# The samples' attention as eight units among the heads' segments, and gated outputs written in place

## The chip, the core and the metric

The kernel runs on one core of a Trainium2 chip. The metric is the device time of one execution in microseconds (us), lower is better. The engines are named as the profile names them: PE is TensorE (PEld its weight loads), DVE VectorE, ACT ScalarE, POOL GpSimd, SP SyncE, which here issues nearly all DMAs (SPq). Each engine works through its own instructions in the order in which they were written, and waits on semaphores.

## What is computed

One layer of a hybrid encoder over a prompt of 1024 tokens and 8 samples of 16 new tokens each, with 256 cached tokens per sample. Half of the heads attend to selected keys, half run a gated delta rule:

```python
h = _rmsnorm(x, norm_w)
q_a, k_a, v_a, z_a, q_i, k_i, w_i, qkv_b, z_b, a_b, b_b = _split_proj(h @ w_in)
# A: 8 query heads on 2 key heads; top-k keys per query, softmax with an ALiBi penalty
o_a = _dsa_attention(q_a, q_i, w_i * IDX_SCALE, k_all, v_all, ki_all, P) * silu(z_a)
# B: 8 heads of a gated delta rule, after a causal convolution of width 4
o_b, s_new = _gated_delta(q_b, k_b, v_b, g, beta, delta_state, min(CHUNK, T))
o_b = _rmsnorm(o_b, gnorm_w) * silu(z_b)
y = x + concat(o_a, o_b) @ w_out          # then a final RMSNorm
```

For the samples, the keys are the 256 cached ones and the sample's 16 new ones (272 in all).

## The kernel before

Six stages follow each other, each a block of its own with a meeting of all engines at its end. `normalise_inputs` and `project_and_select` (until 1735 us of the trace) compute the projection into `proj_scratch` in device memory and the masks of the selected keys. `prepare_heads` (to 1762 us) loads the prompt's keys and values for both key heads (`kT`, `vN`), builds constants on POOL, which then raises `built` (line 799), and computes the gates on DVE. `run_heads` (to 2599 us) does the prompt's attention and the delta rule. `attend_samples` (to 2677 us) does the samples' attention. `project_out` multiplies the outputs of all heads, which the stages before left in `mix_scratch`, by `w_out`.

`run_heads` goes through nine segments, h = 0 to 8. Segment h holds the attention of prompt head h (steps `A_...`, eight tiles of 128 queries), the block solve of delta head h (`D_...`), the turning of the next head's rows (`N_...`) and the recurrence of delta head h-1 with the samples' part of it (`E_...`, `P_...`). Segment 8 holds the last recurrence alone. `segment_order` (line 886) gives every step a position between 0 and 83, sorts them, and each engine emits its part of every step in that one order. So an instruction that must wait holds up everything behind it on its engine, whichever head it belongs to. Bank 6 of PSUM is shared by all turnings (`N_turn`, `A_turn_p`): PE fills it, ACT empties it, and PE may not fill it again before. Bank 4 holds the logits, bank 7 the attention's outputs.

SP issues the loads and stores of a segment in the order of the loop at line 1133; `load_y` (line 1083), `load_qa` (1090), `load_za` (1094) and `store_mixa` (1116) are among them. The gated outputs go to `mixA` and `mixB`, are stored from there, and `za` and `zb` only hold the gates; ACT uses `mixB` as scratch for squares as well (line 1302).

`attend_samples` (line 1712) loads the whole cache, builds its own tables on POOL (`rsel`, `row`, `pcol`, `bval`) and DVE, and works through eight units, one for each key head and pair of samples: four turnings of cached keys (line 1799), the logits with the mask and two products of 64 query rows by 272 keys (1811, 1814), bias, maximum and exponential (1894 to 1897, 1859), three turnings (1833), twelve value products (1846), the scaling (1917), one turning (1822) and the gating (1904).

Of the kernel before, what the change touches and what calls it, by code (L numbers as in the profile page):

```python
# [12 lines left out]
P = 128  # L13
# [689 lines left out]
def prepare_heads(nc, io, scratch, keep, ident, done_with):  # L703

    with ExitStack() as ctx:
# [16 lines left out]
        dist = sbt("dist", [P, SEQ], mybir.dt.int32)  # L722
        loaded, tabled, built, stepped, acted, turned, moved, stored = map(
# [8 lines left out]
        with nc.Block() as block:  # L732
            @block.sync
            def _(sp):
# [4 lines left out]
                sp.dma_start(K["kT"][:, :, :], proj[C_K:C_V, 0:SEQ].rearrange("(n p) t -> p n t", p=P)).then_inc(loaded, 16)  # L739
# [13 lines left out]
                sp.wait_ge(loaded, 16 * 8)  # L753

            @block.gpsimd
            def _(pool):
# [40 lines left out]
                for at in (0, 2 * P):  # L797
                    chain(pool.memset(K["mask"][0:CHUNK, at + CHUNK:at + P], OUT_MASK))
                pool.sem_inc(built, 1)
# [23 lines left out]
            def _(act):  # L823
# [13 lines left out]
                for t in range(NT):  # L837
                    last = nc.scalar.activation(K["vN"][:, t, :, :], kvN[:, t, 2:4, :], ACT.Copy)
                    last.then_inc(drained, 1)

            @block.vector
            def _(dve):
# [32 lines left out]
                chain(nc.vector.tensor_scalar(K["alibi"][:, :], K["alibi"][:, :], 2.0 ** (-8.0 / H) / SCALE, None, ALU.mult))  # L875
                dve.wait_ge(drained, NT)
# [9 lines left out]
def segment_order(h):  # L886
# [7 lines left out]
    if h < H:  # L894
# [22 lines left out]
        track += spread(score(0), 3, 9) + spread(attend(0) + attend(1) + attend(2), 10, 36)  # L917
        track += spread(sum([attend(t) for t in range(3, NT)], []) + [("A_turn_o", NT - 1)], 37, 83)
# [3 lines left out]
    if h:  # L922
# [5 lines left out]
        track += spread(sample, 2, 13) + spread(states, 14, 47) + spread(FINISH, 49, 60)  # L928
    return [step for _, step in sorted(track, key=lambda item: item[0])]


QUADS = [(0, 4), (4, 8), (8, 9)]
# [8 lines left out]
def run_heads(nc, io, scratch, keep, ident, tails):  # L941

    with ExitStack() as ctx:
# [3 lines left out]
        def signal(name, per):  # L947
# [31 lines left out]
        mixB = sbt("mixB", [P, TOK])  # L979
        wq = sbt("wq", [P, DEC_B, 2, DEC_T])  # L980
        swq = sbt("swq", [P, 2, P])
        o_sq = mixB[:, :].rearrange("p (t c) -> p t c", t=TILES)
# [6 lines left out]
        mixA = sbt("mixA", [P, SEQ])  # L989
# [9 lines left out]
        tails_out = signal("tails_out", 1)  # L999

# [18 lines left out]
        PIECES = [(t, c) for t in range(NT) for c in range(0, (t + 1) * P, 512)]  # L1019
        lg_done, lg_ready, max_ready, bias_ready, exp_ready = (signal(n, k) for n, k in (  # L1020
            ("lg_done", len(PIECES)), ("lg_ready", len(PIECES)), ("max_ready", NT + 1), ("bias_ready", NT), ("exp_ready", NT)))
        pv_done, inv_ready, on_ready, on_turned, mixa_ready = (signal(n, NT) for n in ("pv_done", "inv_ready", "on_ready", "on_turned", "mixa_ready"))
# [11 lines left out]

        def piece(t, i):
            return PIECES.index((t, 512 * i))

# [14 lines left out]
        turn = {}  # L1052

        def number(order, h):
            for name, k in order:
                if name in ("N_tails", "N_turn", "A_turn_p", "A_turn_p2"):
                    turn[name, h + int(name[0] == "N"), k] = len(turn) + 1

        number(PREPARE, -1)
        for h in range(H):  # L1060
            number(segment_order(h), h)

        def last_turn(h, t):
            return turn["A_turn_p" if t < 4 else "A_turn_p2", h, t]

# [11 lines left out]
        with nc.Block() as block:  # L1077
            @block.sync
            def _(sp):
                for sig in (mixa_stored, mixb_stored, state_stored, sm_stored, tail_stored, y_loaded, qa_loaded, za_loaded, zb_loaded, s_loaded):  # L1080
                    sp.sem_inc(sig.sem, sig.per)
# [8 lines left out]
                def load_qa(h):  # L1090
                    wait_before(sp, lg_done, h, len(PIECES))
                    sp.dma_start(qa[:, :], proj[C_Q + h * P:C_Q + (h + 1) * P, 0:SEQ]).then_inc(qa_loaded.sem, 16)

                def load_za(h):
                    wait_before(sp, mixa_ready, h, NT)
                    sp.dma_start(za[:, :], proj[C_Z + h * P:C_Z + (h + 1) * P, 0:SEQ]).then_inc(za_loaded.sem, 16)

                def load_zb(h):
                    wait_before(sp, mixb_ready, h, 3)
# [16 lines left out]
                def store_mixa(h):  # L1116
                    wait(sp, mixa_ready, h, NT)
                    sp.dma_start(mix[h * P:(h + 1) * P, 0:SEQ], mixA[:, :]).then_inc(mixa_stored.sem, 16)
# [5 lines left out]
                def store_mixb(h):  # L1124
                    wait(sp, mixb_ready, h, 3)
                    sp.dma_start(mix[(H + h) * P:(H + h + 1) * P, :], mixB[:, :]).then_inc(mixb_stored.sem, 16)
# [3 lines left out]
                load_za(0)  # L1130
                load_state(0)
                store_tails(0)
                load_y(1)
                for h in range(H + 1):
# [5 lines left out]
                    if h + 1 < H:  # L1140
                        store_tails(h + 1)
                    if h:
                        store_state(h - 1)
                    if h + 2 < H:
# [3 lines left out]
                    if h + 1 < H:  # L1148
                        load_qa(h + 1)
                    if h < H:  # L1150
# [3 lines left out]
                for sig in (mixa_stored, mixb_stored, state_stored, sm_stored, tail_stored):  # L1154
# [66 lines left out]
            def _(act):  # L1221
                for sig in (tails_out, squares, rooted, qk_ready, decay_ready, last_ready, wt_ready, uw_ready, uw_sample,
                            o1_ready, sm_out, o_squares, o_rooted, exp_ready):
# [73 lines left out]
                def square(h, t):  # L1297

                    wait(act, o_ready, h, 1 if t == NT else t + 2)
                    if t == NT:  # L1300
                        wait_before(act, mixb_stored, h, 16)
                    do(o_sq[:, t, :], o[:, t, :], ACT.Square, accum_out=osq[:, 0, t:t + 1]).then_inc(o_squares.sem, 1)
# [10 lines left out]
                def p_out(h, t, q=0):  # L1313
                    k = min(4, t + 1 - q)
                    act.wait_ge(six_turned, turn["A_turn_p2" if q else "A_turn_p", h, t])
                    if q == 0:
                        if t >= 2:
                            wait(act, pv_done, h, t - 1)
                        else:
                            wait_before(act, pv_done, h, NT - 1 + t)  # L1320
                    copy(PT[t % 2][:, q:q + k, :], quad(6)[:, 0:k, :]).then_inc(six_out, 1)

                over_heads({
                    "N_tails": turn_tails, "N_turn": natural,
# [857 lines left out]
```

## Time and profile before

| | |
|---|---|
| median of 3 runs | 3116.71 us (3113.48 to 3119.02) |
| the profiled execution | 3113.04 us, its span 3111.3 us |
| PE busy | 2858.8 us (92%), 16235 instructions |
| DVE busy | 1440.3 us (46%) |
| ACT, POOL busy | 913.0 us (29%), 855.3 us (27%) |
| mean granted clock of PE | 0.948 of full |

A time in the rows is in us from the span's start. PE's busy time is that of pipelined instructions whose records overlap, so a share near 100% says that the queue was full, not that the array was. The clock of PE is granted at one of two levels, 2.4 GHz (1.00 in the rows) or 1.2 GHz (0.50). A time in square brackets is the time for which an engine stood idle before an instruction, with what ended it.

### The profile page before, as it was taken

How to read it: one execution, taken by the hardware profiler on the slowest of the kernel's cores; microseconds unless marked ns; L12 is line 12 of the kernel's file. 1: busy time of each engine (PE TensorE's matmuls, PEld its weight loads, DVE VectorE, ACT ScalarE, POOL GpSimd, SP SyncE). 2: the span in 40 equal slices, each digit the busy share in tenths (PEclk: the TensorE clock that was granted, in tenths of full speed). 3: DMA queues.
4: the chain of work that ended last, by engine and by line, in shares of the span. 5: the costliest groups of instructions: out<-in, count | busy, mean ns of one | idle time of the engine just before them, and what ended most of it. 6: DMA issues, size and time to landing. Idle time of an engine off the chain costs nothing. (4 is left out here: it accounts for less than half of the span.)

```text
span 3111.3 us, 43665 instructions
## 1 busy us (share of the span) xinstructions
PE 2858.8 (92%) x16235; PEld 2559.2 (82%) x16275; DVE 1440.3 (46%) x2799; ACT 913.0 (29%) x1846; POOL 855.3 (27%) x613
## 2 busy tenths in 40 slices
PE   4999999999999999999999489999999885799997
PEld 3899889889899898989999477778887773487876
DVE  7000010192186885757530166666776642325253
ACT  5111211232322323221211344444444431223221
POOL 6222112112112121212112233323243310255553
PEclk7999889999999998999999799999999995699999
DMA  3322212212222121212222412121111103446453
GB/s 124 78 78 77 64 56 63 63 54 64 59 59 67 54 65 44 83 49 76 60 65 69 141 47 67 51 74 60 50 63 52 50 30 81 164 150 233 171 188 129
DMA packets 249329, 254.38 MB, mean 82 GB/s; under 512 B 35896, under 2 KB 199264, under 8 KB 247888
## 3 DMA queue, kind: packets, MB, share of 16 engines
q1 hardware_dynamic: 237836, 208.43, 22.3%
q10 hardware_dynamic: 11360, 44.23, 3.5%
q8 instruction: 77, 1.26, 0.2%
q14 instruction: 56, 0.46, 0.0%
HBM read 190.11 MB, written 62.51 MB: 81 GB/s over the span
## 5 line engine op out<-in xcount | busy, mean ns | idle before, releaser
L492 PE MATMUL bank<-hH,wL 128*128 128x384 f32 (+1 forms) x2544 | 853.0, 335 | 14.6 <-POOL wL L338 14.6
L493 PE MATMUL bank<-hL,wH 128*128 128x384 f32 (+1 forms) x2544 | 851.5, 335 | 0.0
L494 PE MATMUL bank<-hH,wH 128*128 128x384 f32 (+1 forms) x2544 | 851.4, 335 | 0.0
L338 POOL TENSOR_TENSOR wL<-raw,wH 128x512 fp32r<-128x512 f32 (+1 forms) x244 | 316.4, 1297 | 1325.7 <-ACT wH L354 1325.7
L492 PEld LDWEIGHTS bank<-hH,wL 128*128 128x128 f32 (+1 forms) x2544 | 477.7, 188 | 19.0 <-POOL wL L338 15.0
L493 PEld LDWEIGHTS bank<-hL,wH 128*128 128x128 f32 (+1 forms) x2544 | 477.7, 188 | 0.9
L494 PEld LDWEIGHTS bank<-hH,wH 128*128 128x128 f32 (+1 forms) x2544 | 477.4, 188 | 0.8
L354 ACT ACTIVATE wH<-raw 128x512 fp32r<-128x512 f32 (+1 forms) x244 | 153.9, 631 | 909.6 <-PE bank L494 774.4
L2020 POOL TENSOR_TENSOR owL<-oraw,owH 128x2048 fp32r<-128x2048 f32 x48 | 224.2, 4671 | 255.5 <-ACT owH L2042 255.5
L1183 POOL TENSOR_TENSOR Bm<-A,keep_level 128x512 f32<-128x512 f32 x168 | 181.8, 1111 | 277.6 <-PE big L1431 165.8
L2081 PE MATMUL ob<-owH,mL 128*128 128x512 f32 x576 | 225.8, 392 | 24.5 <-POOL owL L2020 24.5
L2082 PE MATMUL ob<-owL,mH 128*128 128x512 f32 x576 | 225.0, 391 | 0.0
L2083 PE MATMUL ob<-owH,mH 128*128 128x512 f32 x576 | 224.8, 390 | 0.0
L1640 DVE TENSOR_TENSOR TU<-TU,big 128x512 f32<-128x512 f32 (+1 forms) x216 | 133.3, 617 | 118.9 <-PE big L1446 117.7
L613 DVE TENSOR_SCALAR score<-relued,w_idx 128x512 f32<-128x512 f32 (+3 forms) x10 | 7.4, 739 | 383.0 <-ACT relued L422 382.6
L587 DVE MAX8 top<-score 128x8 f32<-128x1024 f32 (+6 forms) x200 | 175.4, 877 | 6.9
L588 DVE MATCH_REPLACE8 score<-top,score 128x1024 f32<-128x1024 f32 (+6 forms) x200 | 171.6, 858 | 0.0
L2042 ACT ACTIVATE owH<-oraw 128x2048 fp32r<-128x2048 f32 x48 | 91.8, 1913 | 228.1 <-PE ob L2083 212.4
L1446 PE MATMUL big<-WT,TU 128*128 128x128 f32 x816 | 151.2, 275 | 0.0
L2081 PEld LDWEIGHTS ob<-owH,mL 128*128 128x128 f32 x576 | 108.6, 189 | 50.1 <-issue 26.7
L1445 PE MATMUL big<-TU,WT 128*128 128x128 f32 x688 | 133.1, 275 | 0.0
L1226 ACT ACTIVATE WT<-big 128x256 f32<-128x256 f32 (+1 forms) x216 | 78.5, 370 | 177.5 <-PE big L1431 176.0
(310 smaller groups left out, 4364.6 us busy)
## 6 DMA issues: line engine op xcount, KB each, us to landing
raw<-in_w_in SPq DMA_DIRECT2D x240, 256.0 KB, 2.8
oraw<-in_w_out SPq DMA_DIRECT2D x48, 1024.0 KB, 5.2
proj_scratch<-cbuf ACTq DMA_DIRECT2D x28, 576.0 KB, 2.8
proj_scratch<-region ACTq DMA_DIRECT2D x24, 576.0 KB, 3.0
y<-proj_scratch SPq DMA_DIRECT2D x24, 576.0 KB, 5.0
mraw<-mix_scratch SPq DMA_DIRECT2D x12, 768.0 KB, 5.5
x<-in_x_prompt SPq DMA_DIRECT2D x8, 1024.0 KB, 4.9
out_y_prompt<-yv ACTq DMA_DIRECT2D x16, 512.0 KB, 5.7
```

The costliest lines, as they stand in the source:

```text
L338: pool.tensor_tensor(wL[c % 2][:, :, 0:width], raw[c][:, :, 0:width], wH[c % 2][:, :, 0:width].bitcast(F32), ALU.subtract).then_inc(low_re ...
L354: nc.scalar.activation(wH[c % 2][:, :, 0:width], raw[c][:, :, 0:width], ACT.Copy).then_inc(high_ready, 1)
L492: pe.matmul(o, low, hH[:, kk, tok], start=first, stop=False)
L493: pe.matmul(o, high, hL[:, kk, tok], start=False, stop=False)
L494: last = pe.matmul(o, high, hH[:, kk, tok], start=False, stop=end)
L587: chain(V.max(top8[:, :], sc))
L588: chain(V.match_replace(out=sc, in_to_replace=top8[:, :], in_values=sc, imm_value=TAKEN))
L1183: pool.tensor_tensor(Bm[m % 2][:, lo:hi, :], A[:, lo:hi, :], K["level"][:, m, :].unsqueeze(1).to_broadcast([P, n, P]), ALU.mult).then_inc( ...
L2020: pool.tensor_tensor(wL[n % 2][:, :, :], raw[n % 2][:, :, :], wH[n % 2][:, :, :].bitcast(F32), ALU.subtract).then_inc(low_ready, 1)
L2081: pe.matmul(o, mL[:, kk, a], wH[n % 2][:, k, :], start=first, stop=False)
L2082: pe.matmul(o, mH[:, kk, a], wL[n % 2][:, k, :], start=False, stop=False)
L2083: last = pe.matmul(o, mH[:, kk, a], wH[n % 2][:, k, :], start=False, stop=end)
```

## The change

- `attend_samples` and its block are gone. Its tables (`rsel`, `smask`, `s_alibi`) are built in `prepare_heads`, on POOL ahead of `built` and at the end of DVE's part.
- Its eight units run inside `run_heads`: units 0 to 6 in segments 0 to 6, as steps `U_...` between the attention of the first four tiles (positions 10 to 37), unit 7 in segment 8, at positions 3 to 40. A unit has its own small tiles, one set for all units, loaded by SP in the segment before; it uses banks 6, 4 and 7 in turn with the prompt's attention.
- The kept `kT` and `vN` hold one key head and are loaded anew for the second after head 3; PE waits for this ahead of the first logits of head 4.
- `mixA` and `mixB` are gone: the gated outputs are written over `za` and `zb`, so that the next gate's load waits for the store. ACT's squares go to a tile `junk`.

```diff
@@ prepare_heads
-                sp.dma_start(K["kT"][:, :, :], proj[C_K:C_V, 0:SEQ].rearrange("(n p) t -> p n t", p=P)).then_inc(loaded, 16)
+                sp.dma_start(K["kT"][:, :], proj[C_K:C_K + P, 0:SEQ]).then_inc(loaded, 16)
+                sp.dma_start(K["smask"][:, :], scratch["sample_mask"]).then_inc(loaded, 16)
...
+                chain(pool.memset(K["rsel"][:, :, :], 0.0))
+                chain(pool.affine_select(out=K["rsel"][:, :, :], in_=K["rsel"][:, :, :], compare_op=ALU.not_equal, fill=1.0, base=0,
+                                         pattern=[[-2 * DEC_T, DEC_B // 2], [-DEC_T, 2], [0, GROUP], [-1, DEC_T]], channel_multiplier=1))
+                chain(pool.iota(row[:, :], pattern=[[-1, LS]], base=PAST, channel_multiplier=0))
+                chain(pool.iota(pcol[:, :], pattern=[[0, 1]], base=0, channel_multiplier=1))
+                for b in range(DEC_B):
+                    chain(pool.memset(bval[:, 0, b:b + 1], float(DEC_T * b)))
+                    chain(pool.memset(bval[:, 1, b:b + 1], 2.0 ** (-8.0 * (b % GROUP + 1) / H) / SCALE))
                 pool.sem_inc(built, 1)
...
+                chain(V.tensor_tensor(bval[:, 2, :], bval[:, 0, :], K["segcol"][:, :], ALU.mult))
...
+                chain(V.tensor_scalar(K["s_alibi"][:, :], rowf[:, :], col[:, 2:3], None, ALU.mult))
@@ segment_order
+        unit = [[] for _ in range(4)]
+        if h < UNITS - 1:
+            unit = [[("U_turn", 0)], [("U_logits", 0), ("U_bias", 0), ("U_exp", 0)], [("U_turn_p", 0), ("U_values", 0), ("U_scale", 0)], [("U_turn_o", 0)]]
+        track += spread(score(0), 3, 9) + spread(attend(0) + unit[0] + attend(1) + unit[1] + attend(2) + unit[2], 10, 36)
+        track += spread(attend(3) + unit[3] + sum([attend(t) for t in range(4, NT)], []) + [("A_turn_o", NT - 1)], 37, 83)
...
+    if h == H:
+        last = ["U_turn", "U_logits", "U_bias", "U_exp", "U_turn_p", "U_values", "U_scale", "U_turn_o"]
+        track += spread([(name, 0) for name in last], 3, 40)
@@ run_heads, SP
                 def load_za(h):
-                    wait_before(sp, mixa_ready, h, NT)
+                    wait_before(sp, mixa_stored, h, 16)
...
+                def load_kv():
+                    sp.wait_ge(four_done, four["A_logits2", GROUP - 1, NT - 1])
+                    sp.dma_start(K["kT"][:, :], proj[C_K + P:C_V, 0:SEQ]).then_inc(kv_loaded.sem, 16)
+                    sp.wait_ge(seven_done, seven["A_values", GROUP - 1, NT - 1])
+                    sp.dma_start(K["vN"][:, :, :], io["new_v_prompt"].rearrange("a b (t p) k d -> p (a b t) k d", p=P)[:, :, 1, :]).then_inc(kv_loaded.sem, 16)
...
+                    if h < UNITS - 1:
+                        load_unit_keys(h + 1)
                     if h:
                         store_state(h - 1)
+                    if h < UNITS - 1:
+                        store_unit(h)
+                        load_unit(h + 1)
                     if h + 2 < H:
                         load_y(h + 2)
...
+                store_unit(UNITS - 1)
@@ run_heads, PE
+                        if h == GROUP:
+                            pe.wait_ge(kv_loaded.sem, 32)
...
+                def unit_logits(h, _k):
+                    u = unit_of(h)
+                    wait(pe, unit_loaded, u, 112)
+                    pe.wait_ge(six_out, turn["U_turn", h, 0])
+                    pe.wait_ge(four_out, four["U_logits", h, 0] - 1)
+                    pe.matmul(big[:, 4, 0:LS], K["rsel"][:, u % PAIRS, :], K["smask"][:, :], start=True, stop=False, skip_group_check=True)
+                    for j in range(2):
+                        last = pe.matmul(big[j * 64:(j + 1) * 64, 4, 0:LS], qs[:, j, :, :].rearrange("p g t -> p (g t)"), kTs[:, j, :],
+                                         start=False, stop=True, skip_group_check=True)
+                    last.then_inc(four_done, 1)
...
+                def unit_values(h, _k):
+                    pe.wait_ge(six_out, turn["U_turn_p", h, 0])
+                    pe.wait_ge(seven_out, seven["U_values", h, 0] - 1)
+                    for j in range(2):
+                        for n, (c, w) in enumerate(SLICES):
+                            v = vc[:, j, n, :] if n < 2 else vnew[:, j, :]
+                            last = pe.matmul(big[j * 64:(j + 1) * 64, 7, 0:P], pT[0:w, n, j * 64:(j + 1) * 64], v, start=(n == 0), stop=(n == 2))
+                    last.then_inc(seven_done, 1)
@@ run_heads, DVE
-                    V.tensor_tensor(mixA[:, t * P:(t + 1) * P], big[:, 7, P:2 * P], za[:, t * P:(t + 1) * P], ALU.mult).then_inc(mixa_ready.sem, 1)
+                    V.tensor_tensor(za[:, t * P:(t + 1) * P], big[:, 7, P:2 * P], za[:, t * P:(t + 1) * P], ALU.mult).then_inc(seven_out, 1)
@@ build
-            attend_samples(nc, io, scratch, keep, ident)
```

## Rows read from the trace of the kernel before

**Rows 1.** Timeline of SP's issues: first of `attend_samples`, first of `project_out` (start, length).

```profile
2599.71 0.39 SPq L1756 DMA_DIRECT2D kn<-in_cache_k  x1
...
2677.38 0.35 SPq L1981 DMA_DIRECT2D fw<-in_final_norm_w  x1
```

**Rows 2.** Windows: length; PE, PEld, DVE, ACT, POOL busy (count); PE clock; DMA.

```profile
2168.30:2264.00 95.70, 87.48 (x661) 77.17 (x665) 65.87 (x176) 43.81 (x124) 31.27 (x27) 1.00 0.18 61
...
2455.60:2548.90 93.30, 84.39 (x635) 74.45 (x638) 59.92 (x168) 37.63 (x112) 29.77 (x26) 1.00 0.11 37
2548.90:2599.70 50.80, 27.27 (x90) 18.46 (x89) 14.57 (x46) 5.87 (x22) 2.08 (x2) 0.53 0.13 45
2599.70:2677.40 77.70, 53.32 (x200) 29.87 (x200) 16.37 (x59) 14.26 (x41) 3.50 (x20) 0.52 0.33 79
```

**Rows 3.** Timeline of `attend_samples`: a keys' copy; mask products of units 2 and 7; last gating.

```profile
2611.64 0.60 ACT L1856 ACTIVATE kTs<-sb 128x512 f32<-128x512 f32 x1 [0.26 <-PE sb L1799]
...
2629.82 0.41 PE L1811 MATMUL sb<-smask,rsel 128*128 128x272 bf16 x1
...
2661.25 0.41 PE L1811 MATMUL sb<-smask,rsel 128*128 128x272 bf16 x1
...
2673.48 0.29 DVE L1904 TENSOR_TENSOR mixS<-sb,zs 128x128 f32<-128x128 f32 x1 [0.57 <-PE sb L1822]
```

**Rows 4.** Timeline of `attend_samples`: value products of one sample, cached then new.

```profile
2632.79 1.11 PE L1846 MATMUL sb<-vns,pT 128*64 128x128 f32 x4 [0.41 <-ACT pT L1864]
...
2633.83 0.69 PE L1846 MATMUL sb<-vnew,pT 16*64 16x128 f32 x2
```

**Rows 5.** Timeline of DVE in `attend_samples`: bias, scale by the maximum, output's scaling.

```profile
2619.31 0.44 DVE L1894 TENSOR_TENSOR lgs<-sb,alibis 128x272 f32<-128x272 f32 x1 [11.69 <-PE sb L1814]
...
2620.26 0.15 DVE L1897 TENSOR_SCALAR ams<-ams 128x1 f32<-128x1 f32 x1
...
2630.00 0.35 DVE L1917 TENSOR_SCALAR oNs<-sb,ams 128x128 f32<-128x128 f32 x1 [1.02 <-PE sb L1846]
```

**Rows 6.** Windows of 6 us inside segment 3, columns as in Rows 2.

```profile
2096.50:2102.50 6.00, 5.48 (x39) 4.38 (x39) 5.78 (x16) 3.80 (x13) 5.31 (x5) 1.00 0.02 4
...
2108.50:2114.50 6.00, 5.95 (x49) 5.47 (x49) 4.07 (x11) 2.15 (x4) 2.91 (x3) 1.00 0.00 0
```

**Rows 7.** Timeline and SP's waits at the end of `prepare_heads`.

```profile
1754.42 0.41 PE L817 MATMUL gcp<-gnat,keep_cum 128*128 128x64 f32 x2 [2.02 <-POOLq L799]
...
1755.61 1.47 SPq L751 DMA_DIRECT2D out_new_v_sample<-kvN  x1
...
1758.84 0.69 DVE L875 TENSOR_SCALAR keep_alibi<-keep_alibi 128x1024 f32<-128x1024 f32 x1
...
SPq L732 <- DMA out_new_v_sample<-kvN: 4.5, 1, 4.5
```

**Rows 8.** Timeline of the tables that the change moves: POOL's first, DVE's first and last.

```profile
2599.72 0.53 POOL L1780 MEMSET rsel<- 128x512 bf16 x1 [43.21 <-POOLq L1077]
...
2604.48 0.17 DVE L1878 TENSOR_TENSOR bval<-bval,keep_segcol 128x8 f32<-128x8 f32 x1 [8.04 <-POOL bval L1788]
...
2606.86 0.76 DVE L1888 TENSOR_SCALAR alibis<-rowf,col 128x272 f32<-128x272 f32 x2
```

**Rows 9.** Timeline from the last values of head 3 to head 4's logits; DMA issues.

```profile
2167.16 0.35 DVE L1569 TENSOR_SCALAR oN<-big,am 128x128 f32<-128x128 f32 x1 [2.33 <-issue]
...
2170.25 0.22 PE L1356 MATMUL big<-keep_mask,keep_identb 128*128 128x128 bf16 x1
...
za<-proj_scratch SPq DMA_DIRECT2D x8, 512.0 KB, 4.9
```

**Rows 10.** Timeline of PE in the last recurrence, with its waits.

```profile
2552.03 0.77 PE L1484 MATMUL big<-vn_sample,qkd 128*128 128x128 f32 x2 [0.87 <-ACT o L1226]
...
2575.07 0.77 PE L1512 MATMUL big<-vn,kd 128*128 128x128 f32 x2 [0.73 <-DVE o L1663]
```

## What I expect of the change, and why

> **What bounds the kernel now.** I read the windows by stage first, then SP's timeline at the borders of the stages, then the inside of one segment of the heads. The reader is to see four things. One: `attend_samples` is a stretch by itself, from SP's first issue at 2599.71 us to the first issue of `project_out` at 2677.38 [rows 1], 77.7 us in which PE is busy 53 us at half clock, 0.52, and every other engine far less [rows 2]. All of it is on the path, since nothing else runs there. Two: a segment of the heads takes 95.70 us, with PE at full clock and busy 87.48 of them [rows 2] (the windows are cut at the store that closes a segment). PE is the bound, with 8.2 us of idle time in many short waits. Three: around the places where the units go, the bound changes hands. From 2096.5 to 2102.5 DVE is busy 5.78 of 6 us and PE 5.48, twelve us later PE is busy 5.95 and DVE 4.07 [rows 6]. Four: the last recurrence, segment 8, runs at half clock with PE busy 27 of 51 us [rows 2], as PE and DVE take turns.
>
> **The change part by part.** The sum is made against the profiled execution, 3113.04 us, whose span is 3111.3.
>
> Removed is the block `attend_samples` with its meeting of engines: 2677.38 - 2599.71 = **77.7 us** [rows 1]. `project_out` starts after a stretch at half clock in both kernels (0.53 and 0.52 [rows 2]), so I change nothing in it.
>
> The tables go to `prepare_heads`. POOL's part runs from 2599.72 to DVE's start at 2604.48, 4.76 us, and DVE's from there to the middle of the last row, 2607.24 (one of its two products is kept), 2.76 us [rows 8]. POOL's part now stands ahead of `built`, and PE's first product of the gates waits for exactly that today [rows 7]; DVE's chain to 1759.53 hangs on it. DVE would end at 1759.53 + 4.76 + 2.76 = 1767.05. Today the block ends with SP, which issues its last store until 1757.08 and waits 4.5 us, to 1761.6 [rows 7]. The cost is 1767.05 - 1761.6 = **+5.4 us** (5 to 6): 2.1 us of cover under the store are used up, the rest is on the path.
>
> Units 0 to 6 go into segments 0 to 6. Between the mask products of units 2 and 7 lie five periods, 31.43 us, so 6.29 us a unit, paced by PE; the four turnings of keys add 0.86 (0.60 of copy and 0.26 of wait) [rows 3]. That is 7.15 us of PE at half clock and 3.57 at the segments' full clock, if all of it halves. How much a segment grows when PE gets more to do is read from segment 7, which lacks the turnings for a next head: PE has 3.1 us less, and the segment is 2.4 us shorter (and DVE has 6 us less, which helped) [rows 2]. By that rate a unit costs 0.8 x 3.57 = 2.9 us. But a unit falls where DVE has no room: its bias, maximum and factor take from 2619.31 to 2620.41, 1.1 us, and the scaling 0.35 [rows 5]. It also adds hand-overs: the value products come right behind the turning of the weights and wait for ACT's copy, 0.41 us even in the old stage [rows 4]; the turnings share bank 6 with the next head's. I take the whole 3.57 and one such wait, 4.0 us a unit, nearest to the PE rows: 7 x 4.0 = **+28 us**. Lower bound 1 us a unit (the waits of 8.2 us take it up), upper bound the old pace of 6.3.
>
> The second key head's keys and values are loaded after head 3. The keys can go ten us early; the values wait for the last value products, which DVE sees done at 2167.16, and head 4's first logits stand at 2170.25 [rows 9]. SP's issue of about 0.4 us and a landing like that of `za`, also 512 KB, in 4.9 us [rows 9] give 2172.5: PE waits **+2.3 us** (0 to 5, the values come in pieces of 512 bytes, `za` in longer ones). Behind the waiting PE stand the turnings of head 4's queries and the samples' states, hence every engine. It happens once.
>
> Unit 7 lies beside the last recurrence at half clock, where its 7.15 us of PE stand in four pieces, each next to a hand-over in which PE is idle 0.7 to 0.9 us (0.87 and 0.73 [rows 10]). 7.15 - 4 x 0.8 = **+3.9 us** (0.5 to 8). DVE's and ACT's pieces lie under PE's turns. The unit's store is one more issue behind the last `mixB`: **+0.4** (0 to 1.5).
>
> I cost these at nothing. The in-place outputs make `load_za` wait until the store has landed; queued behind it on SP are the load of `zb`, the samples' states and the tails, all wanted many us later, and `za` itself is first read at position 20 of 83, some 20 us into the segment, when store and load (about 8 us) are over. If that cover went, some us a segment would show on DVE. The unit's loads (nine DMAs) and its store stand on SP ahead of `load_y`, whose rows are wanted a good third of a segment later; and each unit's data is asked for a segment ahead. ACT's squares wait for its own square before, which is long done.
>
> Sum: -77.7 + 5.4 + 28 + 2.3 + 3.9 + 0.4 = -37.7 us. The profiled execution would go to 3075.3. It lies 3.7 us under the median of the runs, 3116.71, which would go to **3079.0 us**.
>
> **The rivals.** *The units keep their old pace.* Four 128-column passes of cached values take 1.04 us at half clock [rows 4], four turnings of as many columns 0.86 [rows 3]; the difference, 0.18 us, appears where the shape of the products changes, which a unit does nine times, and nothing says that it shrinks with the clock, nor do the waits for ACT and DVE. If DVE's part adds to PE's in the crowded windows as well, a unit costs 6.3 us: 7 x 6.3 = 44, sum -21.7, **3095.0 us**. Against it: the columns themselves do halve. The Trainium skill, "TensorEngine Tiling", section Key Properties, says that a change of tiling mode drains TensorE, which the 0.18 us agree with. By the rule alone, with drains that don't halve, 9 x 0.09 x 7 = 5.7 us come on top of my sum, 3084.7 us.
>
> *The units hide.* PE has 8.2 us of idle time a segment [rows 2]; if units fill it, they cost 1 us each: 7, sum -58.7, **3058.0 us**. Against it: the idle time is split into waits shorter than a unit's pieces, and segment 7 gave back 0.8 of what it lost.
>
> *Slower: the unit's chain stands bare in PE's queue.* Each step of a unit waits for ACT or DVE, PE runs in one fixed order, and the next logits of the prompt wait for the unit's bias. If the order leaves too little between the steps, PE stands for the whole chain. Alone, unit 7 takes from 2661.25 to 2673.77, 12.5 us [rows 3]: 7 x 12.5 = 87.5, sum +21.8, **3138.5 us**. It decides from (77.7 - 12.0) / 7 = 9.4 us a unit on. Against it: the steps stand 1 to 8 positions apart, a position being 1.15 us (95.70 / 83), with other work between.
>
> **How the numbers follow.** My forecast 0.70, old pace 0.13, hidden 0.12, bare chain 0.05. The range reaches a little past the hidden and the old-pace cases on either side, as each can meet the far end of the single terms: 3060 to 3098. A measurement tells 0.2%, 6.2 us, from no change. All but the bare chain end more than that below; of its 0.05 I give 0.02 to a time within 0.2% and 0.03 to slower, and of the others another 0.01 to slower. Faster 0.94, same 0.02, slower 0.04.
>
> **What would show it.** In the changed profile SP's first issue of `run_heads` stands 5.4 us later and DVE ends `prepare_heads`; the segments 1 to 6 take 99.7 us each; PE has one wait of 2 to 3 us for a DMA ahead of head 4's logits; the stretch from the store that closes segment 7 to `project_out` grows from 50.8 to about 55 us; `project_out` keeps its length. I am wrong if the segments grow by less than 3 or more than 6 us, or if a load of the units makes PE wait.

## The result, and the profile after

The change makes the kernel slower: 3131.51 us, the median of 11 runs (3112.98 to 3134.66), against 3115.90 us in 11 runs of the kernel before beside them. The ratio is 1.005 with a 95% interval of 1.0034 to 1.0066. The profiled execution took 3130.7 us, its span is 3128.8.

The timeline of SP's issues, kernel after, gives the borders (start, length): the first issue of `run_heads`, the stores that close segments 2, 3 and 7, the first issue of `project_out`.

```profile
1770.88 0.34 SPq L1140 DMA_DIRECT2D y<-proj_scratch  x1
...
2113.11 0.33 SPq L1171 DMA_DIRECT2D mix_scratch<-za  x1
2222.49 0.33 SPq L1171 DMA_DIRECT2D mix_scratch<-za  x1
2643.35 0.32 SPq L1171 DMA_DIRECT2D mix_scratch<-za  x1
2695.81 0.33 SPq L1959 DMA_DIRECT2D fw<-in_final_norm_w  x1
```

The windows cut at these stores, kernel after (columns as in [rows 2]): segment 3, segment 7, the last recurrence, `project_out`.

```profile
2113.11:2222.49 109.38, 95.14 (x691) 82.44 (x690) 69.36 (x182) 45.87 (x129) 31.88 (x27) 0.97 0.20 65
2550.05:2643.35 93.30, 84.63 (x640) 74.43 (x638) 59.92 (x168) 37.62 (x112) 29.78 (x26) 1.00 0.11 37
2643.35:2695.81 52.46, 31.07 (x115) 21.07 (x114) 16.14 (x52) 7.50 (x27) 2.08 (x2) 0.57 0.14 45
2695.81:3128.84 433.03, 395.21 (x1728) 324.56 (x1728) 168.86 (x165) 110.00 (x69) 224.81 (x48) 0.96 0.53 185
```

Against [rows 1, 2] the 77.7 us of `attend_samples` are gone, as forecast, and segment 7, which has no unit, takes the 93.30 us that it took. But a segment with a unit takes 109.4 us in place of 95.7. Over segments 1 to 6 (from the store that closes segment 0 to the one that closes segment 6, divided by six) the mean goes from 95.75 to 109.11 us. The account of the span, border by border:

| stretch | change, us |
|---|---|
| up to the first issue of `run_heads` (1762.66 to 1770.88) | +8.2, of which 1.3 ahead of `prepare_heads` |
| segment 0 (118.47 to 124.53) | +6.1 |
| segments 1 to 6 (574.47 to 654.64) | +80.2 |
| segment 7 | 0.0 |
| last recurrence (50.82 to 52.46) | +1.6 |
| `attend_samples` | -77.7 |
| `project_out` (433.92 to 433.03) | -0.9 |
| sum (3111.3 to 3128.8) | +17.5 |

Segments 1 to 6 ate the whole gain. In segment 3 PE is busy 7.7 us more than in [rows 2] and idle 6.0 us more (14.2 against 8.2); the row there is segment 4, and the segments 1 to 4 of the kernel before agree within 0.02 us. PE's longest waits there, kernel after (waiting instruction, releaser: total, times, longest):

```profile
PE big L1474 <- DVE lg L1704: 3.8, 2, 3.6
PE big L1489 <- DVE za L1729: 3.2, 3, 1.9
PE big L1482 <- ACT lg L1410: 1.2, 1, 1.2
PE big L1647 <- ACT nat L1326: 1.1, 1, 1.1
```

Only L1647, the turning of a unit's keys, is an instruction of a unit. The other three (logits, values and turnings) belong to the prompt's attention, which the change was not meant to touch. And the clock, 1.00 over a whole segment before [rows 2], falls twice, each time right behind a stretch in which PE stood idle. Windows of 6 us, kernel after:

```profile
2143.11:2149.11 6.00, 3.74 (x30) 3.61 (x31) 5.44 (x12) 1.80 (x6) 4.44 (x5) 0.97 0.00 1
2149.11:2155.11 6.00, 6.00 (x42) 5.86 (x41) 2.27 (x9) 3.08 (x10) 2.35 (x3) 0.75 0.01 3
...
2209.11:2215.11 6.00, 4.82 (x42) 4.46 (x41) 3.29 (x7) 3.33 (x8) 0.00 (x0) 1.00 0.51 175
2215.11:2221.11 6.00, 4.75 (x29) 4.17 (x28) 0.36 (x2) 1.58 (x3) 0.00 (x0) 0.72 0.00 0
```

**What the diff did besides.** The two `spread` lines deal a range of positions out evenly over a list. The units' eight steps were put into these lists, so nearly every prompt step in them moved as well, by up to 3.1 positions in the first list and 0.74 in the second. Worked out from the formulas, 96 pairs of steps change places, 72 through the first list and 24 through the second. Three of them:

| prompt step | position before | after | passed by or passing |
|---|---|---|---|
| values of tile 2 | 33.6 | 31.5 | goes ahead of `D_level` 1 (32.3) |
| bias of tile 5 | 48.5 | 49.2 | falls behind `P_norms` (49.0) |
| exponential of tile 7 | 76.3 | 76.4 | falls behind `D_solve` 4 |

The second pair can be followed instruction by instruction. The timeline of DVE, ACT and PE, kernel after:

```profile
2177.01 0.21 DVE L1837 RECIPROCAL osq<-osq 128x9 f32<-128x9 f32 x1
2178.79 1.82 DVE L1839 TENSOR_TENSOR o<-o,osq 128x1152 f32<-128x1152 f32 x1 [1.57 <-ACT osq L1405]
2180.53 0.68 DVE L1704 TENSOR_TENSOR lg<-big,keep_alibi 128x512 f32<-128x512 f32 x1
...
2177.26 1.28 ACT L1405 ACT_TABLE_LOAD   x1
2178.55 0.21 ACT L1405 ACTIVATE osq<-osq 128x9 f32<-128x9 f32 x1
...
2181.27 0.28 PE L1474 MATMUL big<-keep_mask,keep_identb 128*128 128x256 bf16 x1 [3.55 <-DVE lg L1704]
```

DVE takes the norms first, waits 1.57 us until ACT has loaded the root's table and taken the root, multiplies 1152 columns in 1.82 us, and only then adds the bias for which PE stands 3.55 us.

### The profile page after: what moved, and what is told of

The parts are those of the page before. It is cut to its first block and busy times, and to the rows that moved or that the text cites. A ratio compares the mean times of both kernels' runs of the same rounds, so it can differ in the third digit from the quotient of the medians.

```text
span 3128.8 us, 43846 instructions
## 1 busy us (share of the span) xinstructions
PE 2858.6 (91%) x16275; PEld 2565.5 (82%) x16275; DVE 1451.0 (46%) x2799; ACT 912.0 (29%) x1844; POOL 860.5 (28%) x613
## 5 line engine op out<-in xcount | busy, mean ns | idle before, releaser
L1549 PE MATMUL big<-TU,Bm 128*128 128x128 f32 x816 | 131.0, 282 | 6.2 <-DVE TU L1793 5.3
```

## The experiments

Theory "places": the shifted prompt steps cost most. Rival "work": the units' own work and hand-overs do. All verdicts go by the mean of segments 1 to 6, as defined above, in one profiled execution of each kernel, since the stages ahead of the heads end up to 19 us apart from one to the next (the first issue of `run_heads` stands at 1755.39 us in e7 and at 1774.13 in e11); the times stand beside it. Within one execution, segments of one kind in which the clock stays at 1.00 repeat within 0.15 us; where it falls, they lie up to 2.5 us apart (106.88 to 109.34 in e7). The diffs show the changed terms of the lines that matter; `...` stands for lines left out.

**Two by two: places and units apart.** `e1_places_only`, with the steps counted and then dropped:

```diff
+    track = [(p, step) for p, step in track if step[0][:2] != "U_"]
     if h == H:
```

> The changed kernel, with every prompt step at the place that the change gives it, but units 0 to 6 are not computed: their steps are counted when the places are dealt out and then dropped, their loads too (their rows of the output are filled by a copy). Only one unit runs, in the last recurrence. Theory 'places': the unit's steps share one list with the prompt's attention, which shifts the prompt's steps by up to two positions against the recurrence, and these shifted steps cost more than the unit's own work. Then the segments 1 to 6 stay long, 102 to 105 us (before 95.8, after 109.1), and the time is near 3095. Theory 'work': the unit's own work and hand-overs cost the 13 us. Then the segments fall to 96 or 97 us and the time to about 3050.

`e2_old_places`, with the prompt's steps where they were and each unit's steps in the gap behind a tile's scaling:

```diff
+        prompt = spread(attend(0) + attend(1) + attend(2), 10, 36) + spread(sum([attend(t) for t in range(3, NT)], []) + [("A_turn_o", NT - 1)], 37, 83)
...
+        for t, steps in enumerate(unit):
+            i = [step for _, step in prompt].index(("A_scale", t))
+            lo, hi = prompt[i][0], prompt[i + 1][0]
+            track += [(lo + (hi - lo) * (n + 1) / (len(steps) + 1), step) for n, step in enumerate(steps)]
```

> All units run, as in the changed kernel, but the prompt's attention steps keep the positions that they have in the kernel before; a unit's steps stand in the gap between two prompt steps. Theory 'places': segments 1 to 6 take 99 to 102 us (the 4 us of the forecast and a little more), time 3070 to 3085. Theory 'work': they stay at 107 to 110 us, time about 3128.

`e3_old_places_no_units` has both edits.

> As e1_places_only, units 0 to 6 are not computed, but with the prompt's attention steps at the positions of the kernel before. What is left of the change is the gated outputs in place, the reload of keys and values, the tables and one unit at the end. Both theories: segments 1 to 6 at 95.5 to 96.5 us, time 3045 to 3050. If the in-place outputs or the loads cost something (a third theory), the segments stand above 97.

| kernel | prompt's places | units 0 to 6 | segments 1 to 6 | time (ratio to before, 95%) |
|---|---|---|---|---|
| before | old | none | 95.75 | |
| e3 | old | none | 95.89 | 3048.12 (0.976 to 0.983) |
| e1 | shifted | none | 103.44 | 3083.97 (0.985 to 0.994) |
| e2 | old | all | 102.06 | 3090.83 (0.990 to 0.995) |
| after | shifted | all | 109.11 | 3131.51 (1.003 to 1.007) |

The shift alone costs 103.44 - 95.89 = 7.55 us a segment with no work added; the units alone cost 6.17. The sum, 13.7, is close to the 13.2 of both together. "Places" holds, and both halves of the loss are sized: the shift is the larger. The segments of e1 and e3 lie in the ranges expected; e2 misses both of its own, by 0.06 us a segment and 5.8 us in the time. e3 also shows that outputs in place cost nothing (segments of 95.7 us), and that the reload of keys and values costs 1.1 us in segment 4 (96.82).

Where a unit's 6.2 us lie is seen in the windows of segment 3, of e3 first and of e2 behind it:

```profile
2079.64:2175.35 95.71, 87.76 (x666) 77.19 (x665) 65.78 (x176) 43.76 (x124) 31.28 (x27) 1.00 0.20 67
```

```profile
2099.48:2201.35 101.87, 91.86 (x691) 79.64 (x690) 67.40 (x182) 45.44 (x129) 31.31 (x27) 1.00 0.21 70
```

PE is busy 4.1 us more and idle 2.05 us more, at full clock in both. Against e2's segment 3, the same 691 products take 109.38 us in the changed kernel: of the 7.5 us between them 4.2 are idle time and 3.3 are the products themselves, at a mean clock of 0.97. The idle part is three hand-overs that e3 lacks, 2.4 us together (PE's waits, e2; the rest of the list is 0.3 us shorter than in e3):

```profile
PE big L1651 <- ACT nat L1330: 1.0, 1, 1.0
...
PE big L1684 <- DVE oN L1727: 0.8, 1, 0.8
...
PE big L1478 <- DVE lgs L1861: 0.6, 1, 0.6
```

**Which list.** `e9_late_places_only` is e1 with the first list dealt out as before.

```diff
-spread(attend(0) + unit[0] + attend(1) + unit[1] + attend(2) + unit[2], 10, 36)
+spread(attend(0) + attend(1) + attend(2), 10, 36)
```

> As e1_places_only (units 0 to 6 not computed, their steps counted and dropped), but only the later list of the prompt's steps, tiles 4 to 8 from position 37 on, keeps the shifted places of the change, by 0.8 of a position at its start and 0.1 at its end; the earlier list has the places of before. It tells which list's shift costs the 7 to 8 us of e1. By the waits of the trace (3.5 us behind the norms, 2 us at the end, a clock of 0.72 behind each of the two) the later list should hold the most: segments 1 to 6 at 100.5 to 102.5 us, time 3076 to 3086. If the earlier list holds the most: 96 to 98.5 us, below 3066.

101.89 us a segment (3072.79 us in the middle of two runs, 3061.33 and 3084.25, too far apart to tell anything): the later list, with 24 changed pairs and a shift of 0.74 of a position at most, costs 6.0 us, the earlier one, with 72 pairs and up to 3.1 positions, 1.55 (103.44 - 101.89). Neither the number of pairs nor the size of the shift tells the price.

**One swap at a time.** `e5_norms_later` puts the norms back behind the bias in the changed kernel; of the 96 changed pairs it undoes this one and one more, and it adds one.

```diff
-spread(FINISH, 49, 60)
+spread(FINISH, 49.6, 60)
```

> The changed kernel with one edit: the output's norms and products begin at position 49.6 and not 49, so that the bias of the prompt's sixth tile stands ahead of the norms on VectorE, as it does in the kernel before. Theory 'places': the wait of TensorE for this bias, 3.55 us in segment 3 after and 1.38 before, goes back to about 1.4; segments 1 to 6 get 1.5 to 2.5 us shorter (about 107), time 3115 to 3122. Theory 'work': no change, 109 us and 3130.

106.95 us a segment, 2.2 less than after; 3120.61 us, against before 0.9985 to 1.003. Segment 7, which didn't need the edit, grew to 94.7.

`e7_solve_later` puts the solving steps back: three pairs undone, one added.

```diff
-spread([("D_solve", t) for t in range(NT)], 69, 82)
+spread([("D_solve", t) for t in range(NT)], 69.25, 82.25)
```

> The changed kernel with one edit: the eight solving steps stand at 69.25 to 82.25 and not 69 to 82, so that the prompt's last exponential, its turning and the output's turning stand ahead of solving steps 4, 5 and 6 again, as in the kernel before. Theory 'places': in the last 10 us of a segment TensorE waits 1.15 and 0.78 us for this exponential and its copy, and its clock then falls to 0.72 over 6 us (1.7 us lost); with the order of before both go, and the segments 1 to 6 take 105.5 to 107 us and not 109.1, time 3108 to 3118. Rival (the unit's work fills the engines and any order gives this): 109 us, 3130.

108.63 us on the mean, 109.2 in segments 1 to 3, and 3123.80 us (1.001 to 1.005): a miss for the theory as I had put it. The two waits did go, and the clock at the segment's end stood at 1.00 again. But behind the wait for the bias, where the changed kernel had kept 1.00, it now fell. Windows of e7, segment 3: the whole, the two behind that wait, and the end.

```profile
2096.84:2206.06 109.22, 96.46 (x691) 83.65 (x690) 69.35 (x182) 45.77 (x129) 31.85 (x27) 0.95 0.21 65
2162.84:2168.84 6.00, 3.57 (x15) 3.39 (x16) 3.32 (x5) 0.69 (x3) 2.08 (x2) 0.58 0.88 304
2168.84:2174.84 6.00, 6.00 (x48) 6.00 (x47) 4.34 (x11) 2.60 (x5) 1.53 (x2) 0.85 0.00 0
2198.84:2204.84 6.00, 5.29 (x44) 4.74 (x43) 1.27 (x5) 3.24 (x7) 0.00 (x0) 1.00 0.20 81
```

PE's idle time fell by 1.5 us (14.2 to 12.8) and its busy time rose by 1.3 (95.14 to 96.46). So I formed the theory that the clock had taken the gain back, which both edits together can test, in `e10_norms_and_solve`.

```diff
-spread(FINISH, 49, 60)
+spread(FINISH, 49.6, 60)
-spread([("D_solve", t) for t in range(NT)], 69, 82)
+spread([("D_solve", t) for t in range(NT)], 69.25, 82.25)
```

> The changed kernel with the edits of e5_norms_later and e7_solve_later together. e5 alone took 1 to 2 us off a segment. e7 alone took its two waits away (2 us less idle), but the segments 1 to 3 stayed at 109.1 to 109.2 us, as the half-clock stretch behind those waits was gone and another stood behind the wait for the bias of the sixth tile, 4.5 us in the windows of 0.58 and 0.85. Theory 'the clock took it back': with this wait gone too, nothing is left to trigger that stretch, and the segments 1 to 6 take 103.5 to 105.5 us, time 3095 to 3108. Rival 'the order at the segment's end is of no account': the segments stay at e5's 106 to 107.5 us, time 3115 or more.

103.68 us, 3096.64 us (0.990 to 0.996). The clock stays at 1.00 in segments 1, 2, 5 and 6, and falls in segments 3 (104.60 us, 0.98) and 4 (105.64 us, 0.97). Segment 2:

```profile
2001.25:2104.18 102.93, 92.44 (x686) 79.77 (x690) 69.58 (x182) 45.45 (x129) 30.76 (x27) 1.00 0.20 64
```

The edit that had brought 0.5 us alone brings 3.3 (106.95 - 103.68) once the other wait is gone. The two edits together account for 109.11 - 103.68 = 5.4 of the shift's 7.55 us; the 1.6 us that are left to e2 are near the earlier list's 1.55.

`e12_one_swap` makes the norms' swap alone, in e3, with no work added. Of all pairs of steps only this one changes places.

```diff
-spread(FINISH, 49, 60)
+[(48.3, FINISH[0])] + spread(FINISH, 49, 60)[1:]
```

> e3_old_places_no_units (units 0 to 6 not computed, the prompt's steps at the places of before) with one step moved: the output's norms stand at 48.3 and not 49, just ahead of the bias of the prompt's sixth tile. No work is added. Theory 'places': VectorE comes to this bias only after the norms' wait for ScalarE's root (with its table load) and the product over 1152 columns; TensorE's wait for it grows from 1.4 to 3 or 4 us and may bring the clock down; segments 1 to 6 go from 95.7 to 97.5 to 100 us, the whole by 11 to 25 us. Rival (one step more or less ahead is hidden by the other engines' slack): under 96.3 us a segment, no change in the time.

99.38 us a segment against 95.89, 3072.50 us against 3048.12. PE's waits for biases, first in segment 3 of e3, then in segment 1 of e12:

```profile
PE big L1486 <- DVE lg L1716: 3.1, 3, 1.5
```

```profile
PE big L1486 <- DVE lg L1716: 5.1, 3, 3.3
```

The longest goes from 1.5 to 3.3 us, and the other rows of PE's waits stay as they were. The windows of segments 1 and 3 of e12:

```profile
1888.38:1986.26 97.88, 87.70 (x661) 77.20 (x665) 66.21 (x176) 43.81 (x124) 30.74 (x27) 1.00 0.18 60
2085.43:2184.50 99.07, 88.90 (x661) 78.45 (x665) 65.67 (x176) 43.81 (x124) 30.55 (x27) 0.98 0.19 65
```

One step, moved by 0.7 of a position, costs 2.2 us where the clock stays and 3.4 where it falls: PE is idle 10.2 us in both segments, but busy 1.2 us longer in the second.

**What a unit need cost.** `e6_units_apart` is e2 with places of their own for the eight steps.

```diff
+PLACES = {"U_turn": 23.7, "U_logits": 25.7, "U_bias": 26.2, "U_exp": 26.7, "U_turn_p": 35.2, "U_values": 36.7, "U_scale": 38.3, "U_turn_o": 47.2}
+            track += [(place, (name, 0)) for name, place in PLACES.items()]
```

> As e2_old_places, but a unit's eight steps stand at places of their own, each a position or more behind the last user of its bank and ahead of the next: the turning of the keys at 23.7, logits, bias and exponential at 25.7 to 26.7, the weights' turning at 35.2, the values at 36.7, the scaling at 38.3, the turning of the output at 47.2. In e2 a unit costs 6.15 us: 4.1 us more of busy TensorE and 2.05 us of idle time, which the trace puts down to three hand-overs (1.0 us behind the copy of natural rows, 0.8 behind the prompt's scaling, 0.6 of the prompt's logits behind the unit's bias). Theory 'hand-overs can be had back': segments 1 to 6 go from 101.9 to 99.8 us, time 3074 to 3078. Rival 'the hand-overs only move, or the new places disturb the prompt's chain again': 101.5 us or more, time 3088 or more.

100.74 us, so a unit costs 4.85; 3078.22 us (0.984 to 0.991). Of a unit's 6.17 us 1.3 came back, 1.1 of them idle time (2.05 to 0.98 us in segment 3), less than the theory had and more than the rival. The rest is mostly PE's own time. A unit's logits and value products at full clock, e6:

```profile
2117.60 0.68 PE L1658 MATMUL big<-kTs,qs 128*64 128x272 f32 x4
...
2133.20 0.65 PE L1675 MATMUL big<-vc,pT 128*64 128x128 f32 x4
2133.78 0.43 PE L1675 MATMUL big<-vnew,pT 16*64 16x128 f32 x2
2134.14 0.65 PE L1675 MATMUL big<-vc,pT 128*64 128x128 f32 x4
2134.72 0.43 PE L1675 MATMUL big<-vnew,pT 16*64 16x128 f32 x2
```

The value products took 1.11 and 0.69 us at half clock [rows 4]: the ratio is 0.6, not 0.5. Taken from start to start, the four cached ones went from 1.04 to 0.58 us.

`e8_two_in_the_last` takes unit 6 out of segment 6.

```diff
...
-        track += spread([(name, 0) for name in last], 3, 40)
+        track += [(p, (name, 0)) for p, name in zip([3, 5, 7, 9, 11, 13, 15, 17], last)] + [(p, (name, 1)) for p, name in zip([19, 29, 31, 33, 36, 39, 42, 45], last)]
```

> As e6_units_apart, but unit 6 leaves segment 6 and runs in the last recurrence ahead of unit 7, whose loads are asked for when unit 6 is through. The last unit adds 1.6 us to the stretch behind segment 7 in the changed kernel (52.5 against 50.8), a unit in a segment about 4 at the least. Theory 'a stretch at half clock with idle engines takes a unit cheaper': segment 6 goes to 95.7, the stretch grows by 1 to 3 us, in all 1 to 4 us less than e6. Rival: the second unit's loads and its chain of eight hand-overs outlast the recurrence, and the stretch grows by more than 5 us.

Segment 6 fell to 95.71, and the last stretch became shorter with two units than with one, 50.10 us against 52.43 (the stretch in e6, then in e8):

```profile
2590.23:2642.66 52.43, 31.05 (x115) 21.05 (x114) 16.12 (x52) 7.50 (x27) 2.08 (x2) 0.57 0.14 45
```

```profile
2585.26:2635.36 50.10, 31.07 (x140) 20.54 (x139) 17.79 (x58) 8.90 (x32) 2.08 (x2) 0.69 0.22 63
```

3073.17 us (0.984 to 0.990) is the lowest median of the kernels that compute all units, but the intervals of e6 and e13 overlap with it.

`e11_three_in_the_last` goes one unit further, and asks for a unit's data as soon as the value products of the one before are done.

```diff
...
+        track += sum([[(p, (name, k)) for p, name in zip(places, last)] for k, places in enumerate(LAST)], [])
...
+LAST = [[1, 2.5, 4, 6, 8, 10, 12, 14], [9, 21, 22.5, 24, 26, 28, 30, 32], [25, 37, 38.5, 40, 42, 44, 46, 48]]
```

> As e8_two_in_the_last, but units 5, 6 and 7 run in the last recurrence, each unit's loads asked for as soon as the value products of the unit before are done. In e8 the second unit came free: its stretch took 50.1 us against 52.4 with one unit, at a granted clock of 0.69 against 0.57. Theory 'TensorE, busy 31 of 50 us at a mean clock of 0.69, still has room': segments 5 and 6 at 95.7, the stretch behind segment 7 at 49 to 53 us, 3 to 6 us less than e8, about 3068. Rival: the chain of three units, each some 13 us with its loads behind the one before, outlasts the recurrence: the stretch grows to 55 us or more and nothing is gained on e8.

Here the rival holds. Segments 5 and 6 take 95.71, but the last stretch grows to 67.5 us. The units share one set of tiles, so the third unit's loads stand 18.5 us behind the second's (SP's first load of each in the timeline, then the window of the stretch, e11):

```profile
2603.22 0.58 SPq L1208 DMA_DIRECT2D qs<-proj_scratch  x1
...
2621.68 0.37 SPq L1208 DMA_DIRECT2D qs<-proj_scratch  x1
```

```profile
2585.83:2653.35 67.52, 45.24 (x165) 28.68 (x163) 19.46 (x64) 10.52 (x37) 2.08 (x2) 0.54 0.22 58
```

The time is 3085.84 us (0.988 to 0.993). How much of the growth is due to the loads and how much to PE, busy 45.24 us at a clock of 0.54, is not shown.

`e13_last_unit_early` asks why e8's stretch was short: e6 with one edit.

```diff
-        track += spread([(name, 0) for name in last], 3, 40)
+        track += spread([(name, 0) for name in last], 3, 17)
```

> e6_units_apart with one edit: the last unit's eight steps stand at 3 to 17 of the last recurrence and not at 3 to 40, the places that e8_two_in_the_last gives to the first of its two units. In e8 the granted clock stood at 1.00 and 0.97 in the first 20 us behind segment 7, in e6 at 0.86 and 0.50, and the stretch took 50.1 against 52.4 us. Theory 'a unit's work packed at the start keeps TensorE busy enough to hold the clock': one unit packed early gives 48 to 50.5 us, with a clock above 0.6, and about 3 us less than e6 in all. Rival 'it takes the work of two units': the stretch stays at 52 to 53 us and the clock at 0.57.

48.45 us with one unit, 2.4 us less than the kernel before needed with none [rows 2]; 3077.75 us in all (0.986 to 0.993). The stretch and its first windows of 10 us in e13, then these windows in e6:

```profile
2590.04:2638.49 48.45, 26.50 (x115) 18.37 (x114) 16.14 (x52) 7.49 (x27) 2.08 (x2) 0.66 0.15 49
2590.04:2600.04 10.00, 7.63 (x44) 4.41 (x44) 3.78 (x13) 2.78 (x9) 2.08 (x2) 1.00 0.33 113
2600.04:2610.04 10.00, 5.91 (x29) 4.52 (x30) 3.84 (x15) 1.21 (x6) 0.00 (x0) 0.80 0.17 52
```

```profile
2590.23:2600.23 10.00, 6.71 (x32) 3.40 (x32) 3.27 (x12) 1.75 (x5) 2.08 (x2) 0.86 0.34 113
2600.23:2610.23 10.00, 6.54 (x24) 5.21 (x24) 3.17 (x12) 1.02 (x4) 0.00 (x0) 0.50 0.17 52
```

Packed early, the unit keeps PE busy where it would have stood, and the clock stays up for some nine us longer. The same 115 products then take 26.5 us of PE in place of 31.05, while its idle time hardly moves (21.95 against 21.38), so the gain is one of clock and not of waits. The seven kernels that keep unit 7 at 3 to 40, with the rest of this stretch unchanged, give 51.0 to 52.5 us.

For the whole the expectation missed: 3077.75 us are not 3 less than e6's 3078.22. In the profiled execution `project_out`, which is the same in both, took 435.81 us against 433.04 in e6, so that 1.2 of the stretch's 4.0 us were left at the end. Whether the early packing lengthens it is not shown.

## Why the prediction was wrong

**Right.** The block's 77.7 us; `project_out` of the same length; the in-place outputs at nothing (e3); SP's longer queue at nothing (no wait of PE in segments 1 to 6 of the changed kernel ends with a unit's load); DVE's tables at 2.74 us against 2.76; segment 7 unchanged. The prediction's own sign of being wrong, segments that grow by more than 6 us, came true.

**The step that failed** is "Units 0 to 6 go into segments 0 to 6". I weighed what a unit adds and asked how far apart its own steps stand, but not what the dealing out does to the steps that were there. The term of the shift, 7.55 us a segment (e1 against e3), is missing from the sum: 45 us over segments 1 to 6 (segment 0 has no recurrence beside it, and the shift costs 0.7 us there, 119.37 in e1 against 118.67 in e3). That steps change places could have been read beforehand, as the positions follow from the formula by hand; their price could not. [rows 6], where now DVE and now PE is full, cover positions 21 to 36, and the first list, which ends there, cost 1.55 us; the 6.0 us lay behind them (e9), at places that I had not looked at. I took a position to be 1.15 us of freedom; 0.7 of one, at the wrong place, cost 2.2 to 3.4 us (e12).

**A term mis-sized.** The unit itself, put at 4.0, cost 6.17 (e2): 4.1 us of PE where I had 3.57, and 2.05 us of hand-overs where I had 0.41. The waits that I counted were those inside the old block; in a segment a unit also waits for banks that the prompt and the next head use. The rival "old pace" had the size (6.3), and its price for the whole, 3095.0, is near e2's 3090.83. On the part in PE: the Trainium skill, "TensorEngine Tiling (Array Packing)", Key Properties, has TensorE drained at a change of tiling mode. By 0.09 us a change and nine changes the prediction had 0.8 us a unit from that; the trace shows 0.5 above the halved time (4.1 - 3.57), which agrees in kind, but no run shows that a drain is the reason. Nor are there nine changes: by the tile sizes in e6's rows there are seven, into and out of the logits and five around the value products, 0.6 us by the same figure.

**The miss closes.** The span was forecast at -37.7 us and moved by +17.5, 55.2 apart: segment 0 gives 2.1 of it (6.1 for 4.0), segments 1 to 6 give 56.2 (80.2 for 24.0), `prepare_heads` 1.5, what lies ahead of it 1.3; the reload's own 2.3, unit 7 with 2.7 and `project_out` with 0.9 go off.

**The slower rival** had the size, and not the mechanism. A unit cost 13.2 us, above its 9.4, but the unit's chain didn't stand bare: with the prompt in its old places PE waits 2.05 us for it, not 12.5. (By the formula a unit's steps stand from 16.3 to 46.4, and 0.9 to 10.4 positions apart, not from 10 to 37 and 1 to 8.) That its 3138.5 us lies near the measured 3131.51 is luck.

**The small terms.** The tables cost 6.9 us, not 5.4. PE's gate products come 4.9 us later, as POOL's tables had it, but at half clock (0.50 from 1760 to 1764 us; in the kernel before 1.00 from 1752 to 1756), and DVE can begin only 0.8 us later still:

```profile
1760.59 0.66 PE L829 MATMUL gcp<-gnat,keep_cum 128*128 128x64 f32 x2 [5.24 <-POOLq L811]
```

The same product took 0.41 in [rows 7]. The first issue of the heads follows DVE's end (1769.30) by 1.6 us. The reload of keys and values held PE for 0.90 us ahead of head 4's logits, not 2.3, and unit 7 with its store cost 1.6, not 4.3 (0.2 to 1.7 over the seven kernels named at e13).

## What to carry to other kernels

In an order written out by hand, price an insertion twice: by its own work with the old steps held still, and by every old step that changes places with one on another chain; list those pairs from the formula, and look for the full engines at each of them, before anything is timed. A wait that goes may come back as clock: judge edits that take away idle time of TensorE together, and by the whole segment. Where TensorE idles at half clock, work from elsewhere may come free when packed in one piece at the start: one unit or two did here, three outlasted the stretch. Look at the stage behind as well before counting the gain.

## What I had not expected of the hardware

**Behind one and the same wait the clock may fall or stay.** In e12 the same 3.3 us wait went with a granted clock of 1.00 in segment 1 and of 0.98, over the whole segment, in segment 3, which took 1.2 us more. In the changed kernel the clock fell behind the values' wait of 1.9 us, which ended at 2148 us, and stayed at 1.00 behind the bias's 3.55 us, which ended at 2181; in e7 it fell behind the latter too. e13 gives segment 4 the order that e6 gives it, and took 102.94 us at 0.98 where e6 took 101.68 at 1.00. What makes the difference is left open by these runs; a difference of 1 us in one segment of one execution says little by itself.

**A product begun while POOL's run takes longer.** The norms' product over 1152 columns took 1.82 us in the changed kernel, begun while POOL's masks were already running, and 1.36 in e2, begun before them. So it is in every run: in segments 1 to 6 of the changed kernel, e1, e7 and e9, where POOL began 1.9 us ahead, it took 1.81 to 1.82 us, and 1.36 in all other segments. In e12 POOL is at rest and the product takes 1.36, so this delay is no part of the price of that swap. POOL in the changed kernel, then DVE and POOL in e2:

```profile
2176.91 4.02 POOL L1283 TENSOR_TENSOR Bm<-A,keep_level 128x512 f32<-128x512 f32 x3 [6.63 <-PE big L1549]
```

```profile
2161.99 1.36 DVE L1843 TENSOR_TENSOR o<-o,osq 128x1152 f32<-128x1152 f32 x1 [0.28 <-ACT osq L1409]
2162.47 3.66 POOL L1287 TENSOR_TENSOR Bm<-A,keep_level 128x512 f32<-128x512 f32 x3 [9.24 <-PE big L1553]
```

The Trainium skill, "SBUF — State Buffer", section "Who interferes with whom", says that a VectorE instruction with two inputs in SBUF contends with a GpSimd instruction that reads SBUF. Both products here are of that kind, and the rows agree; the delay of 0.46 us is this kernel's own.
